# A hybrid decoder step on one core: sample attention in 32 quarters, with the other stages placed between them

### What is the reference?

```python
proj = rms_norm(x) @ w_in                       # 1024 -> u, q, k, v of 512 each
y = gelu(s5_scan(u, x0, ...))                   # 32 groups of 16 channels, 64 complex states each
y = y * sigmoid(y @ w_glu + b_glu)
q, k = rotary(q), rotary(k)                     # 4 heads, 2 x 64 dims
w = softmax(q1 k1) - lam * softmax(q2 k2)       # prompt: causal; samples: 2048 cached keys and their own
o = rms_norm(w @ v) * (1 - lambda_init)
gates = sigmoid(h @ w_gate + b_gate)            # 2 x 1024
x = x + (gates[0] * (y @ w_branch_ssm) + gates[1] * (o @ w_branch_attn)) @ w_out
x = x + moe(rms_norm(x))                        # top 4 of 32 experts, 12 MB of weights each
```

### What was edited?

The samples' attention becomes a loop of 32 quarters (8 batches of four quarters of four pages each). Keys and values get two ring slots each (8 to 11) instead of four. Scores are taken for each quarter. What stood ahead of the attention stands between its quarters now: the k and v projections at quarters 0 to 3, one gate per quarter at 4 to 19, one scan tile (of 16) per quarter at 6 to 21, and from quarter 24 on one head of the prompt's attention, with the GLU and the first branch's product. The input matrices of the scan hold the 32 rows of a tile instead of 128 rows with zeros. `w_in` and `w_gate` are loaded by blocks of 512 columns. The products of the gates and the first branch are kept in the gates' place. ScalarE's PSUM banks go from four to one, and banks 6 and 7 hold the scan's input.

```diff
-RING = [(f"w_in{k}", k, 1, 1, 1) for k in range(8)]
-RING += [(f"w_gate{k}", (8 + k) % 12, 1, 1, 1) for k in range(8)]
-RING += [(f"K{s}", s, 4, NB, 0) for s in range(4)]
...
+LOADS = [(f"w_in{c}{h}", 2 * c + h) for c in range(4) for h in range(2)]
+LOADS += [(f"w_gate{c}{h}", 2 * c + h) for c in range(4) for h in range(2)]
+LOADS += [("w_glu", 0), ("w_bs0", 1), ("w_bs1", 2), ("w_ba0", 3), ("w_ba1", 4)]
+LOADS += [(f"w_out{k}", 5 + k) for k in range(4)]
...
+KSLOT, VSLOT = 8, 10
-FIRST = 5
+FIRST = 9
+GATE_AT, S5_AT, HEAD_AT = 4, 6, 24
...
     def abank():
-        i = na[0]
+        if na[0]:
+            pe.wait_ge(act_done, na[0])
         na[0] += 1
-        if i >= 4:
-            pe.wait_ge(act_done, i - 3)
-        return psum[:, i % 4, :]
+        return psum[:, 4, :]
...
+    def scores(i, q):
+        pe.wait_ge(k_copied, i * NPG + 4 * q + 4)
+        if q == 0:
+            pe.wait_ge(s_qb, 1)
+            if i:
+                pe.wait_ge(s_eTc, i)
         for h in range(H):
             for j in range(4):
-                last = mm(psum[32 * j:32 * j + 32, 2, :], qb[:, i, h, :], KT[:, j::4, h, :], h == 0, h == H - 1)
+                last = mm(psum[32 * j:32 * j + 32, 2, q * P:(q + 1) * P], qb[:, i, h, :], KT[:, q % 2, j, h, :],
+                          h == 0, h == H - 1)
         last.then_inc(s_score, 1)
...
+    def s5_in(j):
+        ct, jj = divmod(j, 4)
+        r = slice(32 * jj, 32 * jj + 32)
+        if j:
+            pe.wait_ge(s_zread, j)
+        for c in range(2):
+            last = mm(psum[:, 6 + c, 0:W5], bbT[r, c, ct, :], u5[r, ct, :], True, True)
+        last.then_inc(s_zin, 1)
+    def s5_out(j):
+        ct, jj = divmod(j, 4)
+        r = slice(32 * jj, 32 * jj + 32)
+        pe.wait_ge(s_state, j + 1)
+        if jj == 0 and ct:
+            pe.wait_ge(s_yread, ct)
+        mm(psum[r, 5, 0:W5], cpad[:, 0, ct, r], zX[:, 0, :], True, False)
+        mm(psum[r, 5, 0:W5], cpad[:, 1, ct, r], zX[:, 1, :], False, True).then_inc(s_yacc, 1)
...
+    for idx in range(4 * NB):
+        i, q = divmod(idx, 4)
+        n = idx - HEAD_AT
+        if S5_AT < idx <= S5_AT + NJ:
+            s5_out(idx - S5_AT - 1)
...
+        if 0 <= n < 7:
+            p_scores(n + 1)
+        if q == 2:
+            if i:
+                exps_turn(i - 1)
+            if GATE_AT <= idx < GATE_AT + 16:
+                gate(idx - GATE_AT)
+            scores(i, 0)
+            keys_turn(i, 2)
+            if i:
+                values(i - 1, 0)
+                values(i - 1, 1)
+            scores(i, 1)
+        else:
+            keys_turn(i, q)
+            if q == 0 and i:
+                scores(i - 1, 3)
+            if q == 3:
+                if i:
+                    values(i - 1, 2)
+                    values(i - 1, 3)
+                scores(i, 2)
+            if GATE_AT <= idx < GATE_AT + 16:
+                gate(idx - GATE_AT)
+        if idx == 0:
+            pe.wait_ge(s_tok, 1)
+            tokens_turn(2)
+            proj(0, 2)
...
+        if S5_AT - 1 <= idx < S5_AT - 1 + NJ:
+            s5_in(idx - S5_AT + 1)
+        if n >= 0:
+            weights_turn(n)
+            if n < 4:
...                                             # GLU product n
+            else:
...
+                branch("w_bs", yT, 2 * n - 8)
+                branch("w_bs", yT, 2 * n - 7)
+            if n == 6:
+                heads_turn(0)
+            prompt_values(n)
...
     # ScalarE
+    for idx in range(4 * NB):
+        i, q = divmod(idx, 4)
+        if q == 2 and i:
+            exps_copy(i - 1)
+        if q == 2 and S5_AT <= idx < S5_AT + NJ - 1:
+            tables(idx - S5_AT + 1)
+        if q == 2 and GATE_AT <= idx < GATE_AT + 16:
+            gate(idx - GATE_AT)
+        keys_copy(i, q)
+        if q != 2 and S5_AT - 1 <= idx < S5_AT + NJ - 1:
+            tables(idx - S5_AT + 1)
+        if q != 2 and GATE_AT <= idx < GATE_AT + 16:
+            gate(idx - GATE_AT)
...
+        if q == 1 and i:
+            exps(i - 1)
...
     # VectorE, one scan tile
+    def s5(j):
+        both = [P, 2, W5]
+        cos_, sin_ = (cs[:, j % 2, c, :].unsqueeze(1).to_broadcast(both) for c in range(2))
+        if j + 1 < NJ:
+            angles(j + 1)
+        v.wait_ge(s_zin, j + 1)
+        v.wait_ge(s_tab, j + 1)
...
+        TT(zA, psum[:, 6:8, 0:W5], cos_, ALU.mult)
+        step(TT(zB, psum[:, 6:8, 0:W5], sin_, ALU.mult))
+        v.sem_inc(s_zread, 1)
...
+        nc.vector.tensor_tensor_scan(zA[:, 0, :], dec, zX[:, 0, :], 0.0, ALU.mult, ALU.add)
+        step(nc.vector.tensor_tensor_scan(zA[:, 1, :], dec, zX[:, 1, :], 0.0, ALU.mult, ALU.add))
...
+        v.sem_inc(s_state, 1)
...
     # SyncE: keys, and the later weights between them
+    for idx in range(4 * NB):
+        if idx >= 2:
+            sp.wait_ge(k_turned, 4 * (idx - 1))
+        page_quarter(sp, ck, idx // 4, idx % 4, KSLOT + idx % 2, s_k[idx % 2])
```

More of the change, by code:

```diff
@@ L185, in numbered @@
     return out
[L188 to L192, removed]
+GATE_AT, S5_AT, HEAD_AT = 4, 6, 24
+ACT_JOB = numbered([("u", 4), ("gate", 16)] + [q for n in range(8) for q in [(f"wT{n}", 1)] + [(f"glu{n}", 1)] * (n < 4)] + [("end", 0)])
+DVE_JOB = numbered([("vec", 1), ("hT", 5), ("q", 2), ("smp", 1), ("qks", 2), ("k0", 1), ("new", 1), ("k1", 1), ("v0", 1), ("prm", 1),
+                    ("x0", 1), ("v1", 1), ("B", 2), ("C", 2), ("qk0", 2), ("qk1", 2), ("scan", 0), ("fin", 1), ("s0", 2)]
+                   + [q for n in range(8) for q in [(f"s{n + 1}", 2)] * (n < 7) + [(f"bs{n}", 2)] * (n >= 4)
+                      + [("oT0", 1)] * (n == 6) + [(f"pv{n}", 1)]]
+                   + [("oT1", 1), ("ml", 1), ("f", 1), ("of", 1), ("oTs", 1), ("ba", 8), ("out", 5), ("h2T", 5), ("lg", 3),
+                      ("pos", 3), ("cnt", 1), ("end", 0)])
 def build(nc, A):
@@ L226, in build @@
         hT = at(0, KD, T)
-        qz = at(0, H, 2, T)
+        oT = at(0, H, T)
+        sg = at(1152, NCT, T)
         h2T = at(0, KD, T)
         x = at(2304, 3, D)
[L230 to L236, removed]
-        I0 = 13824
-        padr, padi = at(I0, NJ, P), at(I0 + 2048, NJ, P)
-        bbT = at(I0 + 4096, 2, NJ, P)
-        rows = at(oth, P)
@@ L269, in build @@
[L269 to L281, removed]
+        KT = at(2304, 2, 4, H, PAGE)
+        vt = at(6400, 3, 512)
+        u5 = at(7936, NCT, W5)
+        yT = u5[:, :, 0:T]
+        h2 = at(8064, 3, D)
+        qT = at(9120, H, T)
@@ new lines, in build @@
+        kT = at(10272, H, T)
+        qb = at(11424, NB, H, 32)
+        E = at(12448, 512)
+        eT = at(12960, 4, P)
+        I0 = 13824
+        gates = at(I0, 16, T)
+        mg = gates[:, 0:KD, :]
+        rows = at(I0, P)
+        prm_in = at(I0 + 128, 2, P, n=16)
+        logdt = at(I0 + 384, 4, n=16)
+        pw = at(I0 + 400, 12, P, n=16)
+        prm = at(I0 + 2000, 4, P, n=16)
+        lamv = at(I0 + 2512, 4, HD)
+        x0rows = at(I0 + 2768, 2, P)
+        bin_ = at(I0 + 3024, 2, NJ, GH)
@@ new lines, in build @@
+        cdup = at(I0 + 3536, 2, NCT, P)
+        S0 = I0 + 4608
+        normj = at(S0, D)
+        bbT = at(S0, 2, NCT, P)
+        t16a = at(S0, NJ, GH)
+        t16b = at(S0 + 256, NJ, GH)
+        bpad = at(S0 + 1024, 2, NCT, P)
+        cpad = bpad
+        qk = at(S0 + 2048, 2, 3, 512)
+        qt = at(S0 + 5120, 4, 256)
+        cs = at(S0 + 2048, 2, 2, W5)
+        zA = at(S0 + 3232, 2, W5)
+        zX = at(S0 + 3824, 2, W5)
+        dec = at(S0 + 4416, W5)
+        osum = at(S0 + 4712, NB, DV)
@@ L282, in build @@
+        zB = at(S0 + 5736, 2, W5)
+        tmp2 = at(S0 + 5736, 512)
+        pS = at(S0, 2, 2, 256)
+        pE = at(S0 + 1024, 2, 2, 256)
+        pW = at(S0 + 2048, 2, 256)
+        pWT = at(S0 + 2560, 2, 2, P)
+        ot = at(S0 + 3072, 2, 512)
+        frow = at(S0 + 4096, 4, P)
+        spread = at(S0, NB * 132)
+        fin = 12448
         mT, lT, wT = (at(fin + i * P, 4, 32, n=NB) for i in range(3))
@@ L425, in _, with load, load_block @@
         def _(sp):
[L426 to L429, removed]
+            def load(name, src, k):
+                sp.dma_start(slot(name).rearrange("p (k n) -> p k n", k=k), src.rearrange("(k p) n -> p k n", p=P)
+                             ).then_inc(loaded[SLOT[name]], 16)
+            def load_block(name, w, c):
+                for h in range(2):
+                    load(f"{name}{c}{h}", w[h * 512:(h + 1) * 512, c * 512:(c + 1) * 512], 4)
             for t, (t0, n) in enumerate(TILES):
@@ L433, in _ @@
             sp.dma_start(pages[:, :], A["page_table"].rearrange("a b -> (a b)").unsqueeze(0)).then_inc(s_pages, 16)
[L434 to L437, removed]
+            for c in range(4):
+                load_block("w_in", A["w_in"][0], c)
             sp.wait_ge(s_pages, 16)
-            for s in range(4):
-                sp.wait_ge(freed[s], free_at(f"K{s}"))
-                pages_of(sp, ck, 0, s, s, loaded[s])
@@ L451, in _ @@
[L451 to L454, removed]
```

(238 more changed lines are left out.)

861 lines of the change are left out of this document (358 added, 503 removed).

### What does the profiler show before the change?

How to read it: one execution, slowest core, us unless ns; L and a number is a source line. 1 busy time by engine, 2 the same in 40 slices (tenths; PEclk the granted TensorE clock), 3 DMA queues, 4 the chain that set the end, 5 groups by cost and what they waited for, 6 DMA issues and landing times.

```text
span 1712.8 us, 17220 instructions
## 1 busy us (share of the span) xinstructions
PE 1447.6 (85%) x6207; PEld 618.0 (36%) x6207; DVE 389.7 (23%) x779; ACT 258.7 (15%) x526; POOL 119.5 (7%) x215
## 2 busy tenths in 40 slices
PE   5968665788868889999999999999999899988880
PEld 4446543444426353333333323233233232222230
DVE  1478766211113160111010010110101101010004
ACT  1122313444420011000000000000000000000001
POOL 0000002034310000000000000000000000000003
PEclk9989886899978958999999999999999999999975
DMA  9420045499970236999999999999999999999944
GB/s 379 102 99 0 0 136 207 140 386 387 371 288 28 123 120 240 411 416 418 419 416 419 417 418 419 416 419 417 417 419 416 418 418 417 419 416 419 416 194 144
DMA packets 124600, 536.27 MB, mean 313 GB/s; under 512 B 20657, under 2 KB 21394, under 8 KB 88690
## 3 DMA queue, kind: packets, MB, share of 16 engines
q1 hardware_dynamic: 97698, 476.22, 69.0%
q0 software_dynamic: 15920, 51.66, 8.4%
q10 hardware_dynamic: 10912, 7.42, 1.4%
HBM read 519.37 MB, written 15.88 MB: 313 GB/s over the span
## 4 chain that ended last, share of the span: by engine, by line
PE 42%; DMA 37%; DVE 10%; issue 4%; ACT 2%; SPq 1%; POOLq 1%; ACTq 1%; POOL 1%; DVEq 0%
PE psum L847 40%; DMA ring<-in_w_gate_up 32%; PE psum L850 3%; DMA ring<-in_cache_k 2%; DMA ring<-in_w_in 1%; DMA ring<-in_w_down 1%; DMA ring<-in_cache_v 1%; ACT arena L646 1%; ACTq L617 1%; DVE ring L1457 1%; DVE arena L1776 1%; DVE ring L1458 1%; POOLq L419 1%; POOL ring L420 0%; SPq L419 0%
## 5 line engine op out<-in xcount | busy, mean ns | idle before, releaser
L847 PE MATMUL psum<-ring,arena 128*64 128x512 f32 (+3 forms) x3728 | 878.1, 606 | 84.8 <-DMA ring<-in_w_down 34.4
L847 PEld LDWEIGHTS psum<-ring,arena 128*64 128x64 f32 (+2 forms) x3728 | 262.0, 139 | 632.3 <-issue 433.6
L847 PE MATMUL psum<-arena 128*128 128x256 f32 (+9 forms) x1150 | 333.1, 504 | 50.8 <-ACT ring L585 29.9
L847 PEld LDWEIGHTS psum<-arena 128*128 128x128 f32 (+4 forms) x1150 | 160.7, 191 | 221.8 <-issue 155.7
L1727 DVE TENSOR_SCALAR arena<-psum 128x256 f32<-128x256 f32 x66 | 24.9, 419 | 699.9 <-PE psum L847 699.9
L847 PE MATMUL psum<-arena,ring 128*128 128x288 f32 x480 | 126.0, 426 | 7.4 <-DVE arena L1325 3.5
L804 POOL DMA_DIRECT2D expert_rows<-arena x66 | 34.1, 522 | 1148.5 <-ACT arena L740 1148.5
L847 PEld LDWEIGHTS psum<-arena,ring 128*128 128x128 f32 x480 | 96.2, 201 | 36.3 <-DVE arena L1325 3.6
L850 PE MATMUL psum<-cst,arena 128*128 128x128 f32 (+4 forms) x315 | 55.9, 309 | 59.9 <-DVE arena L1311 14.5
L420 POOL DMA_DIRECT2D ring<-in_cache_v x128 | 70.0, 547 | 386.3 <-issue 382.8
L850 PE MATMUL psum<-cst,ring 128*128 128x128 f32 x512 | 76.6, 291 | 14.5 <-DMA ring<-in_cache_k 7.7
(11 more groups left out here) (226 smaller groups left out, 476.1 us busy)
## 6 DMA issues: line engine op xcount, KB each, us to landing
ring<-in_w_gate_up SPq DMA_DIRECT2D x264, 1024.0 KB, 21.3
ring<-in_w_down SPq DMA_DIRECT2D x132, 1024.0 KB, 26.3
ring<-in_cache_k SPq DMA_DIRECT2D x128, 256.0 KB, 7.0
ring<-in_cache_v POOLq DMA_DIRECT2D x128, 256.0 KB, 5.8
expert_rows<-arena POOLq DMA_DIRECT2D x66, 128.0 KB, 6.0
ring<-in_w_in SPq DMA_DIRECT2D x8, 1024.0 KB, 16.6
ring<-in_w_gate SPq DMA_DIRECT2D x8, 1024.0 KB, 18.3
expert_rows<-arena POOLq DMA_DIRECT2D x1, 4608.0 KB, 27.6
```

Source lines behind the costliest of these rows:

```text
L847: return nc.tensor.matmul(out, lhsT=a, rhs=b, start=start, stop=stop, skip_group_check=True)
```

### How fast was the old version?

| | |
|---|---|
| time, median of 3 | 1713.89 us (1713.06 to 1715.22) |
| span of the profiled execution | 1712.8 us |
| TensorE (PE) matmul busy | 1447.6 us, 85% |
| VectorE (DVE) busy | 389.7 us, 23% |
| ScalarE (ACT) busy | 258.7 us, 15% |
| read from device memory | 519.37 MB, 313 GB/s over the span |

### Faster or slower?

Change in run time: +1.5%.

The changed kernel takes 1741.97 us (median of 4 runs, 1738.23 to 1744.95) beside 1713.47 us before (median of 4): ratio 1.0152, 95% interval 1.0128 to 1.0176. It is slower by 28.5 us. The profiled execution spans 1736.4 us, 23.6 us more than before.

What follows compares the result with a forecast made beforehand. Dependency chains bind before about 685 us, the weight stream afterwards. Quarters from near 50 us take some 390 us, attention ends near 445 instead of 511, so the stream starts about 65 us earlier: 1648 us, range 1612 to 1690.

Steps and rivals of the forecast that it cites:

- What bounds the kernel: Whole kernel: dependency chains before about 685 us, then the experts' weight stream, unchanged; the end moves only with its start.
- The length of a quarter: Attention loop: a quarter with a gate and a scan block takes about 12 to 13 us; all quarters some 390 us.
- The start of the quarters: Ahead of the attention loop: the quarters start near 50 us.
- The tail: Between attention and experts: 32 branch matmuls (16 us) move inside; attention ends near 445 us instead of 511.
- The other side: Quarters in lockstep of TensorE, ScalarE, VectorE, single banks, table switches: 16 us each, not 12, about 1735 us; slower 0.12.
- the 1 us for each of 32 quarters that was allowed: Scores in the attention loop: 64 matmuls of 128 columns instead of 16 of 512, allowed 1 us more for a quarter.

### Why was the prediction wrong?

**The main cause.** The forecast was 1648 us, faster by 65; measured were 1742, slower by 28.5. The samples' attention keeps only two slots for value pages after the change, and TensorE empties both at once, twice in each batch of four quarters. GpSimd then needs 1.15 us to issue each of eight page loads, and the last page of a slot is there 3.5 to 5 us after its issue, so the second pair comes late in every batch: TensorE waits 60.7 us for value pages, where it waited 7.7 us before, nearly all of it in the last batch. With the value products spread over three places of the batch instead of two (VectorE sums the batch a quarter later for it, and nothing else changes), the kernel took 1685.7 us, 56 us less, and was faster than before by 1.6%. That one wait, with the lower clock that follows it, turns the sign.

**What bounds the kernel: right.** The experts' weight stream was to stay as it is, and the end to move with its start. From the first expert's matmul to the end it is 1039.5 us before and 1038.3 after.

**The length of a quarter: the step that failed.** A quarter with a gate and a scan tile was put at 12 to 13 us, by the work of TensorE in it. The traces give 57 to 59 us for four, 14.3 to 14.7 each. The work was sized rightly: with the values spread, four such quarters take 48 to 49 us, about 12.2 each. All 32 quarters were put at some 390 us and took 473.2; with the values spread they took 413.7, with 27.1 us of waits for value pages still among them. What was missing is the reload of the value slots. The estimate took the attention of a quarter from a stage in which four slots were refilled one by one, and the diff that halves the slots and pairs their uses was read without asking how long a slot takes from its release to its next full state.

**The clock: not in the sum.** A wait costs more than its length. Behind the gap in a batch the granted clock is 0.50 for 5.5 us; over a whole batch it is 0.88, and with the values spread 1.00 in a batch of 48 us. Of the 61 us that the spread gained ahead of the experts, 27 are matmuls that run faster. "TensorE: Matmul & The Clock Gate" of the Trainium skill (What's actually happening) says that the clock gate lets full speed through after activity and falls back to 1.2 GHz when the array idles; the trace agrees, with 1.00, then 0.65 in the gap and 0.50 behind it.

**The start of the quarters: wrong by 31 us.** They were to begin near 50 us and began at 80.7. With one PSUM bank for ScalarE instead of four, the second of the four products of u (the scan's input projection) has to wait until ScalarE empties the first, and ScalarE was issuing 16 small loads until 42.9 us: 22.6 us of standstill. Before the change the same loads and the steps that need them kept ScalarE from copying u until 72.8 us, and with four banks TensorE lost nothing by it. With those loads issued by SyncE the kernel took 1719.3 us, 22.7 less, and the quarters began at 55.6.

**The tail: right in kind, small in size.** 16 us were expected from the branch product that moves inside; what follows the attention became 29 us shorter (144.2 instead of 173.5). The forecast also took 511 us for the old end of the attention, but its last value product ended at 499.8; at 511.3 the GLU product behind it ended, which moves inside as well.

**The other side: near in time, by another mechanism.** The strongest way to a slower kernel was said to be a lockstep of TensorE, ScalarE and VectorE with single banks and table switches, at 16 us a quarter instead of 12 and 1735 us. The mean quarter is 14.8 us (473.2 us for 32). But 4 us more for each of 32 quarters are 128 us, which by the forecast's own sum gives about 1776 us and not 1735; that 1735 lies near the measured time is luck. The mechanism, too, is another one for the most part. Without the sine and sigmoid in the quarters, and so without most of the 44.8 us of table loads there, the first expert's rows were written only 7 us earlier, and the wait for values stayed at 60.2 us. So most of these loads lie beside TensorE's work. "ScalarE: Activation LUTs" of the Trainium skill (What ACT_TABLE_LOAD costs) gives a load about 1283 ns, and 2.66 us with a drain for every switch; the trace agrees on the load, with a mean of 1283 ns, but shows no drain: where ScalarE switches without waiting, its next activation begins 1.3 us after the end of the one before. The single bank was right as a suspect at one place, the start. In the quarters no run changed it; TensorE's waits for ScalarE there come to 27 us in all.

**What is left.** With both stalls mended the kernel takes 1659.1 us, 3.3% less than before and inside the forecast's range of 1612 to 1690. The gain that was forecast from the interleaving exists; two waits that it made hid it. That this lies within 11 us of the 1648 is in part luck: the attention still ends at 480.9 us there and not near 445, and the shorter tail makes up for much of it.

### What carries over to other kernels?

When a change takes slots away or pairs their uses, work out for one slot the time from its release to its next full state (here 7.5 us from the first of its four issues until TensorE could use it, and 14 us for the second of two that are released together) and lay it beside the time to the next use (6 and 9 us): a ring that is idle half of the batch can still be empty twice in it. Such a repeated gap is easy to find in a trace; "Perfetto Trace Analysis" of the Trainium skill (Optimization Strategy) says that consistent bubbles can mean that buffers are too few. Here the same two slots did with 27.1 us of waits instead of 60.7 once their uses were spread; whether four slots would do better no run shows. And when an engine gets one bank to empty, look at everything that stands ahead of its first copy in program order, the issue of transfers too.

### What did the runs show of the hardware?

- Issuing a small load took ScalarE 0.45 us as a rule, but in the chain of waits single ones held it for 7.09 and 10.43 us while the w_in loads were on their way, and it did nothing else in that time: its first copy of u came at 42.94 us. In the kernel before one such issue took 23.86 us.
- A gap of 6.5 us in which TensorE did 1.1 us of work was followed by 5.5 us at a granted clock of 0.50. Of what the spread of the values gained, the matmuls that had been slower were nearly as much (27 us) as the waits themselves (34 us).
- Scores in 1024 instructions of 128 columns took 36.9 us with the values spread (29.1 us for 256 of 512 columns before): cutting them by four cost 8 us in all, less than the 1 us for each of 32 quarters that was allowed.
